# Recurrence stage: products of forms and inverses alternate in joint items, with a new order of the items

**Trace summary.** One profiled execution on the slowest core, in us unless ns is written; L12 is line 12 of the kernel. 1 busy time (PEld: TensorE's weight loads), 2 busy tenths in 40 slices (PEclk: granted clock), 3 DMA queues, 4 the chain that ended last, 5 costly groups with the idle time before them and its releaser, 6 DMA issues. The chain is left out here.

```text
span 3558.5 us, 87352 instructions
## 1 busy us (share of the span) xinstructions
PE 3422.9 (96%) x33525; PEld 2982.7 (84%) x33525; DVE 1655.7 (47%) x3032; ACT 1352.8 (38%) x2912; POOL 1743.1 (49%) x1622
## 2 busy tenths in 40 slices
PE   8999899999998999999999999999989999999999
PEld 8999788888886998888888887777769988888887
DVE  7112455555554275444444533333343744445444
ACT  6212444444443133333333434444453333333335
POOL 5443365565554534554545544344343354545455
PEclk9999999999999999999999999999999999999999
DMA  4422201111113111111111144444442111111111
GB/s 155 152 94 82 73 24 38 38 39 38 38 31 115 63 38 48 44 46 47 43 50 43 52 115 102 107 105 96 95 120 66 41 45 45 45 50 42 47 44 73
DMA packets 432743, 233.86 MB, mean 66 GB/s; under 512 B 190979, under 2 KB 417043, under 8 KB 431558
## 3 DMA queue, kind: packets, MB, share of 16 engines
q1 hardware_dynamic: 428882, 215.40, 21.8%
q10 hardware_dynamic: 3572, 14.33, 1.0%
HBM read 187.69 MB, written 47.21 MB: 66 GB/s over the span
## 5 line engine op out<-in xcount | busy, mean ns | idle before, releaser
L2614 DVE TENSOR_TENSOR H<-ps,H 128x512 f32<-128x512 f32 x608 | 419.6, 690 | 463.1 <-PE ps L2277 462.4
L2165 POOL TENSOR_TENSOR split<-work,split 128x512 fp32r<-128x512 f32 x280 | 379.7, 1361 | 493.9 <-ACT split L2436 486.8
L2277 PE MATMUL ps<-split,split 128*128 128x512 f32 x1824 | 514.0, 390 | 0.0
L2330 PE MATMUL ps<-xs,split 128*128 128x512 f32 x1920 | 512.5, 393 | 0.0
L1326 PE MATMUL ps<-arena 64*64 64x64 f32 (+1 forms) x9984 | 401.5, 225 | 16.9 <-issue 5.8
L2330 PEld LDWEIGHTS ps<-xs,split 128*128 128x128 f32 x1920 | 349.9, 188 | 68.1
L2277 PEld LDWEIGHTS ps<-split,split 128*128 128x128 f32 x1824 | 339.9, 188 | 70.9 <-DVE H L2614 0.7
L1326 PEld LDWEIGHTS ps<-arena 64*64 64x64 f32 x9984 | 347.9, 135 | 60.5 <-issue 30.2
L2330 PE MATMUL ps<-split,split 128*128 128x512 f32 x1440 | 366.1, 390 | 0.5 <-issue 0.5
L3204 PE MATMUL ps<-xs,split 128*128 128x384 f32 x1656 | 359.8, 354 | 2.6 <-POOL split L3118 2.6
L601 PE MATMUL ps<-mixed,wsplit_mix 128*128 128x384 f32 x1872 | 331.6, 339 | 7.6 <-DVE mixed L824 7.6
(11 more groups left out here) (325 smaller groups left out, 5908.4 us busy)
## 6 DMA issues: line engine op xcount, KB each, us to landing
work<-in_ffn_w_gu SPq DMA_DIRECT2D x168, 256.0 KB, 2.9
work<-in_ffn_w_down SPq DMA_DIRECT2D x168, 128.0 KB, 2.3
work<-in_cache_v SPq DMA_DIRECT2D x64, 256.0 KB, 3.9
work<-in_cache_k SPq DMA_DIRECT2D x256, 64.0 KB, 2.2
rkv_scratch<-lora ACTq DMA_DIRECT2D x24, 576.0 KB, 2.8
stage_mix<-in_rwkv_w_rkv SPq DMA_DIRECT2D x24, 512.0 KB, 3.8
work<-in_attn_w_qkv SPq DMA_DIRECT2D x24, 512.0 KB, 4.2
h_scratch<-H SPq DMA_DIRECT2D x2, 4608.0 KB, 12.5
```

The source lines that it names most:

```text
L2165: pool.tensor_tensor(w[1], frm, w[0].bitcast(F32), ALU.subtract).then_inc(u_lo, 1)
L2277: last = pe.matmul(full(DOWN + j % 2), w[part][:, (m % 2) * P:(m % 2 + 1) * P], mem.hid[xpart][:, SEG[h]], start=(a == 0), stop=(a == 2))
L2330: last = pe.matmul(full(to), unit(i)[part][:, k * P:(k + 1) * P], operand[xpart][:, k, :], start=(first and k == 0 and a == 0), stop=(k == ...
L2614: dve.tensor_tensor(at, full(DOWN + j % 2), at, ALU.add).then_inc(added, 1)
```

**Timings so far.**

| what | value |
|---|---|
| time before, median of 3 | 3573.81 us (3572.91 to 3578.58) |
| the profiled execution's own time, its span | 3560.2 us, 3558.5 us |
| PE busy | 3422.9 us, 96% |
| PE weight loads (PEld) busy | 2982.7 us, 84% |
| DVE, ACT, POOL busy | 1655.7, 1352.8, 1743.1 us |
| products of `heads` with `arena` (line 1326), first and last start | 449.0 to 1123.6 us |
| products of `cross` with `arena` (line 1332), first and last start | 437.2 to 1132.4 us |
| records of these two | 9984 and 4448 |
| products of `cross` with the identity | 1728 records |
| granted clock in the recurrence | 0.97 to 1.00 |

**Reference program.**

```python
def step(S, inp):
    r_t, w_t, k_t, v_t, na_t, b_t = inp
    sa = jnp.einsum('bhvk,bhk->bhv', S, na_t)
    S = S * w_t[:, :, None, :] + sa[..., None] * b_t[:, :, None, :] + v_t[..., None] * k_t[:, :, None, :]
    return S, jnp.einsum('bhvk,bhk->bhv', S, r_t)
...
s_final, out = lax.scan(step, s0.astype(f32), xs)
out = jnp.moveaxis(out, 0, 1)
mean = jnp.mean(out, axis=-1, keepdims=True)
var = jnp.mean(jnp.square(out - mean), axis=-1, keepdims=True)
out = ((out - mean) * lax.rsqrt(var + LNX_EPS)).reshape(B, T, D) * lnx_w + lnx_b
bonus = jnp.sum(r_h * k_h * r_k, axis=-1, keepdims=True) * v_h
out = (out + bonus.reshape(B, T, D)) * g
```

**Modification.** Forms and updates that are neighbours in TensorE's order are joined to one item (`both`), in which the products of `heads` and of `cross` alternate; the first part of a serial step and a square that follows it become `beside`. The two strings are new. `rkr` and `rk` come after all of a pair's writes, loads of `r` and `v` are issued at another place, and `pc` has three slots in place of two. The waits of the joined items are those of both parts.

```diff
-FIRST = ("CCCCCCCCCCCCCCCCCCCCCCBBBEBBCBBCEBBCBBFFCBEFEFEFEFEBFEBBECEFEFBEFFCF")
+FIRST = ("CCCCCCCCCCCCCCCCCCCCBBBCCCBCCCCBCCEBECBBEBCBCECFFBCFCCFCCFEBFCFCEBCCFCCCBEBEBFCECCFECFECCCE")
 PATTERN = (
-    "EDEACFCABAEAFCECFACECFADEACFCAECDAFECACDACFCCCECACFBACECDADAEDAAFAAEDFCEAAFAEBAEFBEACCACEBACDEABEABCEABACBBACE"
-    "EBABEFDFAEAABFABEAFBEAAABFEAFECBAEFAAAAEFEBFAEFAFAF")
+    "EBADFBAEDABEAFDFEADAFBAEFAAECDADADBFECAFEACFBEBCFAEDAECCAABFAEADAECAFCEADABFCEABECACFAEACEAAEFCAFCAEECABABFAAA"
+    "EFACBEACAFBECCAACFACEBBFCAAEAFCEBBECAAEFCEAFEACFCCE")
...
-    m.pc = cut(2 * 24).rearrange("p (e c) -> p e c", e=2)
+    m.pc = cut(3 * 24).rearrange("p (e c) -> p e c", e=3)
...
-    out += [("kexp", o, c) for c in range(3)] + [("k2", o, None), ("b", o, None), ("write", o, 0), ("rkr", o, None)]
-    for c in range(3):
-        out += [("write", o, c + 1), ("rk", o, c)]
-    return out + [("write", o, 4)]
+    out += [("kexp", o, c) for c in range(3)] + [("k2", o, None), ("b", o, None)] + [("write", o, g) for g in range(NG)]
+    return out + [("rkr", o, None)] + [("rk", o, c) for c in range(3)]
...
+def joined(items):
+    out = []
+    for key in items:
+        before = out[-1] if out else None
+        if before and before[0] == "form" and key[0] == "invert" and key[2][2] == 1:
+            out[-1] = ("both", key[1], (key, before))
+        elif before and key[0] == "form" and before[0] == "invert" and before[2][2] == 1:
+            out[-1] = ("both", before[1], (before, key))
+        elif before and before[0] == "step" and before[2][1] == 0 and before[2][0] and key[0] == "invert" and key[2][2] == 0:
+            out[-1] = ("beside", before[1], (before, key))
+        else:
+            out.append(key)
+    return out
...
-    return out, for_tensor, pieces
+    return out, joined(for_tensor), pieces
...
+            load(1)
             for p in range(PAIRS):
-                if p + 1 < PAIRS:
-                    load(p + 1)
...
                     gate_weights(p)
+                if p + 2 < PAIRS:
+                    load(p + 2)
...
+            def form_part(pr, n, part):
+                e, fb = pr % 2, bank[:, FORM[(NCH * pr + n) % 2], :]
+                if part == 0:
+                    cross(fb[:, 0:128], m.kb[:, e, n, :], m.ar[:, e, n, :])
+                elif part == 1:
+                    cross(fb[:, AB], m.ar[:, e, n, 0:64], m.bb[:, e, n, :])
+                    cross(fb[:, KT], m.kb[:, e, n, :], None)
+                elif part == 2:
+                    cross(fb[:, 192:320], m.bb[:, e, n, :], m.ar[:, e, n, :])
+                else:
+                    cross(fb[:, BT], m.bb[:, e, n, :], None)
+                    cross(fb[:, VT], m.vb[:, e, n, :], None).then_inc(formed, 1)
...
+                elif what == "both":
+                    (_, _, (g, l, _)), (_, fp, n) = arg
+                    G = GROUPS[g][1]
+                    pe.wait_ge(q_ready[LINE[g]], levels_before(pr, g) + l)
+                    form_start(fp, n)
+                    for q in range(G):
+                        last = first_update(g, q)
+                        form_part(fp, n, 4 // G * q)
+                        if l < LEVELS[g]:
+                            last = second_update(g, q)
+                        if G == 2:
+                            form_part(fp, n, 2 * q + 1)
+                    last.then_inc(m2_done[LINE[g]], 1)
+                elif what == "beside":
+                    (_, _, (n, _)), (_, ip, (g, l, _)) = arg
+                    G = GROUPS[g][1]
+                    step_start(pr, n)
+                    level_start(ip, g, l)
+                    for q in range(G):
+                        last = square(ip, g, l, q)
+                        if q == 0:
+                            state_values(n)
+                        elif q == 1 and not first_out(n):
+                            read(pr, n)
+                    last.then_inc(m1_done[LINE[g]], 1)
```

More of the change, by code:

```diff
@@ L851 @@
 FIRST = (
-    "CCCCCCCCCCCCCCCCCCCCCCBBBEBBCBBCEBBCBBFFCBEFEFEFEFEBFEBBECEFEFBEFFCF")
+    "CCCCCCCCCCCCCCCCCCCCBBBCCCBCCCCBCCEBECBBEBCBCECFFBCFCCFCCFEBFCFCEBCCFCCCBEBEBFCECCFECFECCCE")
 PATTERN = (
-    "EDEACFCABAEAFCECFACECFADEACFCAECDAFECACDACFCCCECACFBACECDADAEDAAFAAEDFCEAAFAEBAEFBEACCACEBACDEABEABCEABACBBACE"
-    "EBABEFDFAEAABFABEAFBEAAABFEAFECBAEFAAAAEFEBFAEFAFAF")
+    "EBADFBAEDABEAFDFEADAFBAEFAAECDADADBFECAFEACFBEBCFAEDAECCAABFAEADAECAFCEADABFCEABECACFAEACEAAEFCAFCAEECABABFAAA"
+    "EFACBEACAFBECCAACFACEBBFCAAEAFCEBBECAAEFCEAFEACFCCE")
 def constant_views(m, ap):
@@ L1377, in read, with step_start, form_start @@
                 cross(out_of(n), m.s[:, n % 2, :], m.ar[:, pr % 2, n, 64:128], False, False).then_inc(read_done, 1)
+            def step_start(pr, n):
+                pe.wait_ge(s_ready, 16 * pr + n)
+                pe.wait_ge(w_values_done, 17 * pr + n)
+                cross(bank[:, WU, 0:64], m.ar[:, pr % 2, n, 0:64], m.s[:, n % 2, :], False, True).then_inc(w_done, 1)
+            def form_start(pr, n):
+                now = NCH * pr + n
+                pe.wait_ge(consts, 16)
+                pe.wait_ge(written_dve, NG * pr + group_of(n) + 1)
+                pe.wait_ge(written_pool, NG * pr + group_of(n) + 1)
+                pe.wait_ge(written_act, NG * pr + group_of(n) + 1)
+                if now >= 2:
+                    pe.wait_ge(tm_ready, now - 1)
@@ new lines, in level_start, with square @@
+            def level_start(pr, g, l):
+                line = LINE[g]
+                pe.wait_ge(lt_ready[line], levels_before(pr, g) + l)
+                pe.wait_ge(x_ready[line], xs_before(pr, g) + l)
+                if l == 1 and folds_before(pr, g):
+                    pe.wait_ge(fold_ready[line], folds_before(pr, g))
+            def square(pr, g, l, q):
+                line = LINE[g]
+                return heads(bank[:, M[line], q * 64:(q + 1) * 64], m.lt[:, line, (levels_before(pr, g) + l - 1) % 2, q, :], m.xy[:, line, q, 0:64])
@@ L1379, in stream, with first_update, second_update @@
+            def first_update(g, q):
+                line = LINE[g]
+                return heads(bank[:, M[line], q * 128:q * 128 + 64], m.xy[:, line, q, 64:128], m.q[:, line, q, :])
+            def second_update(g, q):
+                line = LINE[g]
+                return heads(bank[:, M[line], q * 128 + 64:q * 128 + 128], m.q[:, line, q, :], m.xy[:, line, q, 64:128])
             def stream(products):
@@ L1443, in _ @@
                 elif what == "form":
[L1444 to L1457, removed]
+                    form_start(pr, arg)
+                    for part in range(4):
+                        form_part(pr, arg, part)
                 elif what == "invert":
@@ L1459, in _ @@
                     g, l, half = arg
-                    G, line = GROUPS[g][1], LINE[g]
-                    n = levels_before(pr, g) + l - 1
-                    mb, xy, qs = bank[:, M[line], :], m.xy[:, line, :, :], m.q[:, line, :, :]
                     if half == 0:
[L1464 to L1470, removed]
-                    else:
-                        pe.wait_ge(q_ready[line], n + 1)
-                        for q in range(G):
-                            last = heads(mb[:, q * 128:q * 128 + 64], xy[:, q, 64:128], qs[:, q, :])
+                        level_start(pr, g, l)
@@ L1475, in _ @@
+                        for q in range(GROUPS[g][1]):
+                            last = square(pr, g, l, q)
+                        last.then_inc(m1_done[LINE[g]], 1)
+                    else:
+                        pe.wait_ge(q_ready[LINE[g]], levels_before(pr, g) + l)
+                        for q in range(GROUPS[g][1]):
+                            last = first_update(g, q)
                             if l < LEVELS[g]:
-                                last = heads(mb[:, q * 128 + 64:q * 128 + 128], qs[:, q, :], xy[:, q, 64:128])
@@ L1477, in _ @@
-                        last.then_inc(m2_done[line], 1)
+                                last = second_update(g, q)
[3 more added lines that the diff above has]
+                    G = GROUPS[g][1]
+                    pe.wait_ge(q_ready[LINE[g]], levels_before(pr, g) + l)
+                    form_start(fp, n)
+                    for q in range(G):
+                        last = first_update(g, q)
+                        form_part(fp, n, 4 // G * q)
+                        if l < LEVELS[g]:
+                            last = second_update(g, q)
+                        if G == 2:
+                            form_part(fp, n, 2 * q + 1)
+                    last.then_inc(m2_done[LINE[g]], 1)
+                elif what == "beside":
[9 more added lines that the diff above has]
+                            read(pr, n)
+                    last.then_inc(m1_done[LINE[g]], 1)
@@ L1495, in _ @@
                         else:
-                            pe.wait_ge(s_ready, 16 * pr + n)
-                            pe.wait_ge(w_values_done, 17 * pr + n)
```

(18 more changed lines are left out.)

**Predicted.** It took the recurrence as bound by TensorE's small products, busy 95.75 of 100 us. A ceiling of about 120 us, less losses of 30, 25 and 5 to 10 us and existing overlap, left about 55 us: 3519 us, range 3480 to 3556.

**After the run.** The kernel now needs 1.0% less time.

The kernel after takes 3537.36 us (median of 4 runs, 3530.49 to 3546.33) against 3573.36 us before: a ratio of 0.9898, 95% interval 0.9874 to 0.9923, or about 36 us less. Run again later, it took 3535.4 us, ratio 0.9894 (0.9868 to 0.9920). Its profiled execution took 3546.33 us, more than its median, and that of before 3560.2 us, less than its median. The granted clock goes the same way: 0.992 over the traced execution of before, 0.987 over that of after. The two traces differ by only 13.9 us of span for that reason, and are read for where the time goes, while the sizes come from the medians. The kernel before has 3573.36 us here, the median of four runs; the table of before has three of them.

A forecast was written before the change was run, and what follows sets the result against it.

The forecast's parts named there:

- 65 us of losses: Recurrence stage: alternating widths 30 us, joint-item waits 25 us, longer start 5 to 10 us, taken from the ceiling.
- a ceiling of 120 us: Recurrence stage: most that running side by side could hide, 95 us from forms beside updates and 29 us from steps beside squares.
- The rate of alternating products: TensorE in the recurrence: `heads` and `cross` in turn start about 15 ns each, a run of one kind 29 ns each.
- The loss of a quarter: In joint items: single and double widths alternate, so perhaps a quarter of the saving is lost, 30 us.
- the number of joint items: New pattern: nearly all 18 forms of a pair beside an update; 17 at 0.7 us hidden, 95 us over 8 pairs.
- about 12 steps a pair: Serial steps: each with 12 records of `cross` beside a square, at most 0.3 us each, 29 us.
- The price of a joint item: Form beside update: 32 records at 29 ns, 0.92 us for a full update; 0.7 us hidden taken for each form.
- the overlap that is there without the change: TensorE in the kernel before: some neighbours overlap already, counted against the gain with no size given.
- The loss by waiting: Joint items wait for the later of two producers, with GpSimd at 70% in an ordered queue, 25 us.
- The longer start: Start string of the stage: being longer, it leaves less filler for the last pair, a loss of 5 to 10 us.
- The moved loads, the third slot of `pc` and the later `rk`: Loads, `pc` buffer and writes ahead of `rk`: cost nothing while they arrive in time.

**Why the prediction was right, and where it was off.**

It forecast 3519 us within 3480 to 3556, and 3537 us were measured. The direction, the main mechanism and the range held; of the forecast gain of 55 us about 36 came. That the net is this near has some luck in it: the forecast took 65 us of losses from a ceiling of 120 us, and the ceiling was about twice too high, for two reasons given below.

The main cause of the measured outcome is that products of `heads` and of `cross`, which use different quadrants of the array, run side by side when they alternate. With the same order, the same joint items and the same waits, but all products of one kind ahead of the other, the kernel took 3566.2 us, against 3537.4 with the alternation: about 30 us. TensorE's busy time over five pairs of heads was 400.1 us without it and 367.3 with it, where up to 5 us of the difference are the granted clock's. The new order without any joint item took 3558.0 us, 15 us less than before. The joint items in the old order took 3566.0 us, 9 us less than before. The two together give 36 us, more than their sum; the new order lays 95 forms (the 24 products of `cross` for a chunk) beside an update (up to 32 products of `heads`), and the old one 53. The mean granted clock was a little higher after (0.9888 against 0.9875): by time multiplied by clock, an estimate, about 30 of the 36 us are left.

- **The rate of alternating products was right.** The forecast read from a few rows of before that `heads` and `cross` products in turn start four in 0.06 us, and the joint items after show four in 0.05 to 0.06 us. A form with a full update takes 1.02 us, hardly more than the form alone. The Trainium skill, in the page TensorEngine Tiling, section The Solution, counts four independent tiles of 64 x 64 in the array; by those starts, the trace agrees. The loss of a quarter that was expected because products of 64 and of 128 columns alternate was too large there: 1.02 us against 0.92 is a tenth.
- **The step that failed first is the number of joint items.** The forecast took 17 forms a pair as joined, since 17 of 18 stand next to E or F in the string, and about 12 steps a pair as set beside a square. But E and F also stand for squares, `x0` and folds, and only an update counts. The new order joins 13 forms in each of seven rounds of the pattern and 4 before them, 95 in all and not 136, and 17 steps with a square in the whole stage, not 96. By the forecast's own price the ceiling is about 90 us (2928 and 200 hidden records at 29 ns), not 120.
- **The price of a joint item was the second step that was off.** The forecast counted a hidden record at 29 ns, 0.92 us for a full update, and only named the overlap that is there without the change, at no price. With the same items not alternated, an update and its form take 1.66 us from first to last start and the next item starts 1.50 us after them, not 1.84, since two runs overlap where they meet. Alternated they take 1.00 us. So a full item saves 0.5 to 0.65 us, and the 95 items about 45 to 60 us (an estimate from these medians). Between the first outputs of the second and of the seventh pair, a pair took 85.3 us before, not 80, and 81.3 after, not 68.
- **The loss by waiting was of about the right size and of the wrong cause.** The forecast put 25 us on joint items that wait for two producers while GpSimd is at 70%, if a pair comes down to 68 us. GpSimd was busy 255 of 406.5 us, 63%. The idle time of TensorE grew by 18.9 us in five pairs, and its part with no visible releaser by 20.9 us. This part is TensorE waiting for its own instructions, which the forecast did not have at all. Numbered in order of start, 31 of the 65 gaps over 0.6 us after (34.1 us) end at the same place in a block of 256 instructions (places 165 and 166), against 5 of 37 before (6.4 us) and 7 of 49 with the products not alternated; and 35 of the 65 end 1.25 to 1.6 us after a transfer of instructions has ended. Joining the items without alternating made the kernel 8 us slower than the new order alone, and waiting for two producers may be in that.
- **The longer start was underrated, and paid back.** From the first product of the stage to the first pair's first outputs it took 110.7 us in place of 91.9 (415.2 to 525.9, and 414.6 to 506.5). A part of that is the clock: 27 us of this stretch ran at the lower level (1.2 GHz) after and 10 us before, and with the joint items in the old order, again with 27 us at the lower level, it took 99.0 us. The seventh pair's first outputs to the last gate product took 116 us in place of 126. The forecast took 5 to 10 us for a last pair with less filler work, and the end was shorter instead.
- **The moved loads, the third slot of `pc` and the later `rk`**, which the forecast had at no cost, show in no large wait of the traces. They were not tried by themselves, and are part of the 15 us of the order.

**What to carry to other kernels.**

When TensorE is bound by small products, look at which quadrants neighbours in its queue use: two runs of different quadrants, one behind the other, overlap only where they meet (1.5 to 1.66 us here for two of 0.92), and the same products alternating take hardly more than one of them (1.0). Price the saving against what overlaps already. Count joint places from the list of items, not from the letters that produce it. And after such a step look at idle time that no engine is to blame for: when TensorE works off its instructions faster, their supply can become the next limit. Numbering the engine's instructions and looking whether the gaps fall at one place in a block shows it from the trace alone. That fewer instructions would then gain more than a better order is likely, but was not tried.

**What the runs showed of the hardware.**

- Long gaps of TensorE can be waits for instructions. In the kernel after, 18 of 23 gaps over 1 us end 1.27 to 1.57 us after the end of a 16 KB instruction transfer (before: 3 of 9 within 1.25 to 1.6 us), and 31 of 65 gaps over 0.6 us end at place 165 or 166 of a block of 256 instructions. The Trainium skill, in the page Runtime: NRT & Kernel Launch, section Instruction fetch mechanics, says that instructions arrive in blocks of 16 KiB, or 256 of them, and that the cost of crossing into the next is mostly hidden. The block agrees with the trace (3.52 MB in 215 transfers). That it is hidden holds before (0.6 us of "issue" idle time in five pairs) and not after (21.5 us). A kernel with fewer instructions and the same products was not run, so that what the supply costs in all is known only from the gaps.
- A wait on a semaphore that has long been reached is not free on TensorE: 2280 instructions of this kind, between the products of the joint items, cost 105 us without the alternation, 46 ns each, more than the 29 ns between two products of one kind. With the alternation they cost 144 us, and the products of the two kinds then mostly followed one another.
- Two runs of products in different quadrants overlap by a few products where they meet. With the joint items not alternated, the next run's first products start up to 0.17 us before the last ones of a form (644.37 and 644.54 us).
- The weight loads of the two kinds go side by side as well, although both kinds use all rows of the array. In the view of PE's weight loads after, near 636.4 us:

```profile
636.38 0.14 PEld L1347 LDWEIGHTS ps<-ident,arena 64*64 64x64 f32 x1
636.38 0.14 PEld L1341 LDWEIGHTS ps<-arena 64*64 64x64 f32 x1
636.38 0.14 PEld L1347 LDWEIGHTS ps<-ident,arena 64*64 64x64 f32 x1
636.38 0.14 PEld L1341 LDWEIGHTS ps<-arena 64*64 64x64 f32 x1
```
